# Unread 16-bit products behind the up tiles of a PEER mixer, and five up tiles moved between the comparisons

### What does this kernel compute?

```python
u = jnp.take(down, ib, axis=0)
hidden = jnp.einsum("rd,rhkd->rhk", xb, u)
act = gb * jax.nn.gelu(hidden, approximate=False)
v = jnp.take(up, ib, axis=0)
return jnp.einsum("rhk,rhkd->rd", act, v)
...
h = rms_norm(h, final_norm_g)
return h[:, N_META:]
```

### Which lines change?

Behind each of the up tiles 16 to 28 TensorE multiplies five times a 128x128 identity in bf16 with 512 columns of `code` into PSUM bank 1, which nothing reads. Tiles 9 to 13 are now multiplied after the rows 27 to 31 of comparisons, and the two steps of dealing that TensorE does come behind tiles 16 and 20 instead of 13 and 18.

```diff
+BUSY_FROM, BUSY_TO, BUSY = HALF, TILES - 4, 5
+B_IDLE = 1
...
-UP_AFTER_ROW = {18 + i: i for i in range(9)}
-INDEX_AFTER, WEIGHTS_AFTER = 13, 18
+UP_AFTER_ROW = {18 + i: i for i in range(14)}
+INDEX_AFTER, WEIGHTS_AFTER = 16, 20
...
+        def stay_busy():
+
+            for _ in range(BUSY):
+                matmul(ps[:, B_IDLE, :], ident_bf[:], code[:, 0:COLS], start=True, stop=True)
+
...
             if i == WEIGHTS_AFTER:
                 move_weights()
+            if BUSY_FROM <= i <= BUSY_TO:
+                stay_busy()
```

### What did one profiled run look like?

One profiled execution on the slowest core, in us unless ns is written; L12 is line 12 of the kernel. 1 busy time (PEld: TensorE's weight loads), 2 busy tenths in 40 slices (PEclk: granted clock), 3 DMA queues, 4 the chain that ended last, 5 costly groups with the idle time before them and its releaser, 6 DMA issues.

```text
span 398.1 us, 5913 instructions; the slowest of 8 cores (395.5 to 398.1 us)
## 1 busy us (share of the span) xinstructions
PE 293.4 (74%) x2016; PEld 120.4 (30%) x2016; DVE 147.3 (37%) x261; ACT 118.6 (30%) x241; POOL 126.9 (32%) x143
## 2 busy tenths in 40 slices
PE   0499766887958765676554548989899789899855
PEld 0134222345513111041023212222224344456523
DVE  0500725400100023008046599999975500160001
ACT  0120200100410123011010267999886454400001
POOL 0000000014000000000782258898887755236400
PEclk9999998997595698556556558999999699979868
DMA  8999999999999999999999999999999999999990
GB/s 231 321 350 333 334 353 350 342 344 293 343 348 337 339 341 351 342 345 305 348 339 334 342 342 345 334 337 297 341 337 338 338 338 335 339 300 347 341 307 30
DMA packets 19216, 129.54 MB, mean 325 GB/s; under 512 B 2900, under 2 KB 3284, under 8 KB 3660
## 3 DMA queue, kind: packets, MB, share of 16 engines
q1 hardware_dynamic: 9074, 65.22, 48.5%
q0 software_dynamic: 9680, 63.19, 47.0%
q10 hardware_dynamic: 434, 0.76, 0.7%
HBM read 134.92 MB, written 0.26 MB: 340 GB/s over the span
## 4 chain that ended last, share of the span: by engine, by line
SPq 28%; PE 24%; DMA 24%; DVE 9%; issue 8%; ACT 5%; POOL 1%; DVEq 0%; ACTq 0%; POOLq 0%
SPq L348 25%; DMA ring<-in_weights 18%; PE ps L847 7%; DMA ring<-in_up,index_up 6%; DVE ring L1133 5%; PE ps L829 4%; PE ps L898 4%; ACT same L583 4%; SPq L352 2%; PE ps L858 2%; PE ps L624 1%; PE ps L901 1%; PE ps L698 1%; PE ps L656 1%; PE ps L648 1%
## 5 line engine op out<-in xcount | busy, mean ns | idle before, releaser
L451 POOL DMA_INDIRECT ring<-in_down,index x32 | 48.6, 1518 | 121.1 <-PE ps L624 94.7
L583 ACT ACTIVATE same<-ps,small 128x1024 f32<-128x1024 f32 (+7 forms) x80 | 76.5, 962 | 30.6 <-PE ps L829 22.2
L1133 DVE SCALAR_TENSOR_TENSOR ring<-ring,xrep 128x2048 f32<-128x2048 f32 x32 | 71.7, 2287 | 17.3 <-DMA ring<-in_down,index 17.1
L624 PE MATMUL ps<-ring,hg 128*64 128x512 f32 x192 | 48.5, 635 | 27.4 <-DVE fold_rep L955 15.9
L847 PE MATMUL ps<-same,spread 128*32 128x512 f32 (+3 forms) x288 | 53.2, 586 | 3.4 <-DVE spread L1142 3.3
L447 POOL DMA_INDIRECT ring<-in_up,index_up x30 | 41.9, 1395 | 26.1 <-PE ps L901 13.1
L624 PE MATMUL ps<-ring,xg 128*32 128x512 f32 x128 | 28.7, 971 | 21.7 <-DMA ring<-in_weights 21.7
L829 PE MATMUL ps<-code 32*128 32x512 bf16 (+3 forms) x144 | 34.2, 391 | 13.4 <-ACT same L583 10.6
L898 PE MATMUL ps<-ring,spread 128*32 128x384 f32 x240 | 35.4, 572 | 5.9 <-DMA ring<-in_up,index_up 5.7
L624 PE MATMUL ps<-ring,mix 128*32 128x512 f32 x128 | 24.2, 846 | 11.8 <-DMA ring<-in_weights 11.8
L624 PEld LDWEIGHTS ps<-ring,hg 128*64 128x64 f32 x192 | 13.9, 143 | 55.4 <-issue 55.1
(11 more groups left out here) (217 smaller groups left out, 300.3 us busy)
## 6 DMA issues: line engine op xcount, KB each, us to landing
ring<-in_weights SPq DMA_DIRECT2D x60, 1024.0 KB, 33.6
pool_w<-in_pool_w SPq DMA_DIRECT2D x1, 1024.0 KB, 37.0
keys<-in_keys SPq DMA_DIRECT2D x1, 1024.0 KB, 33.6
hT<-in_hT ACTq DMA_DIRECT2D x1, 512.0 KB, 7.9
ring<-in_down,index POOLq DMA_INDIRECT x32
ring<-in_up,index_up POOLq DMA_INDIRECT x30
out<-out_sb SPq DMA_DIRECT2D x1, 192.0 KB, 2.1
vec<-in_vec ACTq DMA_DIRECT2D x1, 160.0 KB, 11.9
```

Of the source, the lines that this page charges most:

```text
L451: nc.gpsimd.indirect_dma_start(rows[:, :], None, down_d, bass.IndirectOffsetOnAxis(ap=index[:, i:i + 1], axis=0)).then_inc(s_rows[load % R ...
L583: nc.scalar.activation(same[n % len(same)][:, lo - h * SPLIT:hi - h * SPLIT], seen.rearrange("p a c -> p (a c)")[:, lo - h * SPLIT:hi - h ...
L624: m = matmul(ps[part:part + width, bank, :], stationary[:, k0 + k, :], ring[c % RING][:, k * COLS:(k + 1) * COLS], start=(r == 0 and k * w ...
L1133: v_.scalar_tensor_tensor(out=rows, in0=rows, scalar=1.0, in1=xrep[:], op0=ALU.mult, op1=ALU.mult, accum_out=hidden[:, i:i + 1]).then_inc( ...
```

### How fast was the old version?

| | |
|---|---|
| median of 3 runs | 400.88 us (400.65 to 401.97) |
| profiled execution, its own time | 399.71 us |
| span of its slowest core (core 0) | 398.1 us |
| spans of all cores | 395.5 to 398.1 us |
| TensorE busy, core 0 | 293.4 us (74%) |
| VectorE, ScalarE, GpSimd busy, core 0 | 147.3, 118.6, 126.9 us |
| mean granted TensorE clock, core 0 | 0.824 |
| DMA bytes, mean rate, core 0 | 129.54 MB, 325 GB/s |

### What happened to the run time?

Slower: a run takes 2.9% more time than it did.

The changed kernel takes 411.93 us (median of 6 runs, 411.08 to 418.96) against 400.73 us: ratio 1.029, 95% interval 1.024 to 1.034. The ratio compares means without the slow run of 418.96 us, in which the cores of one die show a granted clock near 0.78. The profiled execution took 411.78 us.

What follows compares the result with a forecast made beforehand. Gathers bound core 0, TensorE core 1: there 15.6 us of products, less about 3.4 us of clock and little idle time, gave some 12 us, a span near 407.7 us; with the median 2.8 us above the span, 410 us (403.5 to 416).

Steps and rivals of the forecast that it cites:

- That TensorE is the limit on some cores already: Behind 335 us on core 1, with core 3 alike: no transfer is waited for, tiles follow at 0.86 us.
- That the move does nothing by itself: Tiles 9 to 13 between the last comparisons: same work, delaying the merge by about what they save behind it.
- the sum: On core 1: 15.6 us of products, less about 3.4 us of low clock and little idle time, some 12 us later.
- The price of the products: Behind each of 13 tiles: five products cost 1.07 to 1.6 us, 14 to 21 us in all.
- The term of 15.6 us: TensorE time of the added products, 13 tiles at 1.2 us per tile.
- That the products give back two low stretches on core 1, 3.4 us: After the merge: two low-clock stretches go, each worth two tiles at 1.70 instead of 0.86 us, together about 3.4 us.
- Core 0 "about uses up" the products: On core 0, where gathers set the end: the products about use up the waits and the gain of the clock.
- Which core ends last: At the end of the kernel: core 1, some 12 us later, at a span near 407.7 us.
- The way to the other side: Transfers limit every core, products fit in the waits, tiles 29 to 32 at full clock: saves 2.6 us; faster 0.05.

### Why was the prediction right, and which steps were not?

The main cause is the time of the unread products on TensorE. Five take 1.33 us behind each of 13 tiles, 17.3 us in all. They exceed the idle time that they could fill, so that TensorE sets the end on all eight cores: none waits for a gather any more. With the products alone, tiles 9 to 13 left where they were, the kernel took 409.93 us; with the move of these tiles alone, without products, 400.93 us, level with the kernel before; the changed kernel took 411.93 us. Compared with the move alone, TensorE's idle time between the second merge and the last tile fell from 7.2 to 2.7 us on the mean of the cores, and the time at the low clock from some 15 to 9 us, an estimate from the mean granted clock; the stretch grew by 8.9 us. The idle time (4.4 us) and the clock (2.8 us, as a tile takes 1.7 us at the low clock and 0.86 us at the full one) make up 7.2 of the 8.4 us by which it grew less than the products take. From the kernel before to the changed one the mean span rose by 8.9 us as well; the slowest span rose by 12.1 us, because the cores no longer end together.

- **That TensorE is the limit on some cores already: right.** Before the change cores 1 and 3 waited for no gather behind 335 us, and the others for 2.1 to 11.5 us in all. On core 1, the stretch from the second merge to the last tile is 32.8 us with the move alone and 47.9 us with the products added: 15.1 us more, 2.2 us less than the sum of the products. Most of the 2.2 us is time that the move alone lost near the end: the twelve tiles ahead of its last one took 12.00 us in place of 12 x 0.86 = 10.3 us, with a stop near 381 us whose cause the trace does not name.
- **That the move does nothing by itself: right in the time, incomplete in the sum.** It delays the second merge by 4.8 us, about what five tiles of 0.86 us cost, and takes them away behind it. What the sum left out is the dealing: with three tiles instead of five in front of it, TensorE waits 1.8 to 3.2 us there in the changed kernel. On core 1 the wait went from 0.3 to 2.5 us. Where gathers set the end this costs nothing; where TensorE does, it is not hidden.
- **The price of the products: a little low.** The sum took 1.2 us a group, between bounds of 1.07 and 1.6 us; 1.33 us were measured. The term of 15.6 us should have been 17.3 us. Five products in a row do cost only about 0.21 us each, but each group adds 0.26 us around it. The Trainium skill, "TensorE: Matmul & The Clock Gate", section "Wait — 56ns, not 53.3ns?", gives about 216 ns from start to start for back-to-back products of 512 columns at the full clock and 427 ns at half of it. The runs agree at the full clock: three more products added 0.64 us at the 2.4 GHz level; the price at half of it was not measured apart.
- **That the products give back two low stretches on core 1, 3.4 us: half right.** The later one, around the second step of the dealing, is gone: from 370 us to the last tile the granted clock is 1.00. The one around the first step is not. Behind the longer wait for the dealing, that step (the first row is before, the others the changed kernel) and the first group of products ran slowly (granted clock 0.57 from 360 to 365 us):

```profile
362.97 1.92 PE L873 MATMUL ps<-loose_at,taken 128*128 128x1 f32 x16 [0.29 <-DVE taken L1247]
```

```profile
360.85 3.55 PE L875 MATMUL ps<-loose_at,taken 128*128 128x1 f32 x16 [2.50 <-DVE taken L1256]
364.25 2.29 PE L894 MATMUL ps<-code,ident_bf 128*128 128x512 bf16 x5
```

- **Core 0 "about uses up" the products: wrong.** The prediction expected the waits for gathers and the regained clock to take in nearly all of the products there. Core 0's span rose by 7.1 us, from 398.1 to 405.2 us. Numbers from before the change would have said about as much: 15.6 us of products less 5.7 us of waits for gathers on core 0 and 2.6 us of clock leave 7.3 us. The sum was made on core 1 alone. That 7.3 lies so near 7.1 is partly luck: the products cost more, 2.6 us went to the dealing (0.3 us before), and the clock gave back more than 2.6 us (the time at the low level behind the merge fell from some 20 to 10 us, an estimate from the mean granted clock).
- **Which core ends last: wrong, and the time was hit by luck in part.** The forecast added 12 us to core 1, for a span of 407.7 us, and took that for the whole chip. Core 1 rose by 9.0 us, to 404.5 us, and even that with a merge 2.0 us earlier than before (350.62 against 352.63 us), though five tiles had been put in front of it. The slowest core of the profiled execution is core 5 with 410.2 us, which before the change waited 7.4 us for gathers. Its merge came at 357.72 us, the latest of all. So 410 us came near 411.93 us because a core that is 3.2 us below its forecast was overtaken by another that the sum did not look at. When a core reaches its merge is not fixed by the change: in four kernels with the same program up to the merge (the changed one, the move alone, and two with fewer products) core 5 got there between 347.63 and 357.72 us. Before, the waits for gathers evened out such differences: cores whose merges lay between 343.46 and 353.45 us ended within 2.6 us, as the stretch behind the merge took 36.9 to 48.6 us. In the changed kernel it takes 46.4 to 49.0 us on every core, so the differences pass through to the end. In all its six runs the mean span of cores 4 to 7 was 4.5 to 7.6 us longer than that of cores 0 to 3; with the products alone cores 0 to 3 were longer, by 3.4 to 5.7 us; with the move alone the two lay within 2.2 us in nine of ten runs. What decides which half is late stays open.
- **The way to the other side (products fit into the waits, 398.3 us): wrong, as fewer products in the right place show.** With products behind tiles 26 to 28 only, a core that waits does run its last tiles at 0.86 us instead of up to 1.7 us, but cores that don't wait pay about 4 us; the kernel took 402.11 us.

### What carries over to other kernels?

Work that only keeps the clock up is free just where the engine would have waited, and on every core: add it up and set it against the smallest wait among the cores, not that of the profiled slowest one. Here two of eight cores had no wait for gathers at all, as the waits of each core show. And a limit that comes at about the same time on all cores (here the gathers: where a core waited, the last wait ended between 384.4 and 386.2 us) hides differences in when they arrive at it; whoever replaces it by work of each core's own gets the slowest arrival as the end.

### What did the runs show of the hardware that was not expected?

Ring slots that came free earlier did not bring the gathers in earlier. With the move alone the five moved tiles give their slots back before the merge instead of behind it (on core 6 tile 9 starts at 336.83 us instead of 346.70 us), and still the last wait for a gather ended at 385.43 to 387.97 us on the cores that had one, against 384.44 to 386.17 us before. The DMA engines had next to no idle share to give: on core 6 their mean busy share from 300 to 385 us was 0.99, before and with the move alone.
